# Output projection of the last feed-forward tiles lags by one more tile, with four slots for the transposed activations

**Profiler page.** How to read it: one execution, slowest core, us unless ns; L and a number is a source line. 1 busy time by engine, 2 the same in 40 slices (tenths; PEclk the granted TensorE clock), 3 DMA queues, 4 the chain that set the end, 5 groups by cost and what they waited for, 6 DMA issues and landing times.

```text
span 673.5 us, 9620 instructions; the slowest of 8 cores (668.3 to 673.5 us)
## 1 busy us (share of the span) xinstructions
PE 635.9 (94%) x2916; PEld 485.4 (72%) x2916; DVE 519.8 (77%) x473; ACT 473.3 (70%) x514; POOL 24.7 (4%) x39
## 2 busy tenths in 40 slices
PE   0899999989999999999999899999999999999994
PEld 0667777767777876777777677777777787677763
DVE  1688788868888378968788887887888738888884
ACT  3497677668777369767777977777877727877663
POOL 2200000010100010000000000000010000000000
PEclk9899999989999999999999999999999999999998
DMA  8979999999999669999999999999998966999970
GB/s 218 336 241 329 345 334 341 341 320 325 342 301 335 235 209 310 328 339 343 339 341 312 316 331 337 343 342 343 315 346 265 343 231 221 328 336 343 343 270 27
DMA packets 29856, 206.16 MB, mean 306 GB/s; under 512 B 3722, under 2 KB 3850, under 8 KB 5488
## 3 DMA queue, kind: packets, MB, share of 16 engines
q1 hardware_dynamic: 28032, 199.23, 88.3%
q0 software_dynamic: 1776, 6.31, 2.9%
HBM read 204.41 MB, written 1.12 MB: 305 GB/s over the span
## 4 chain that ended last, share of the span: by engine, by line
PE 75%; DMA 9%; ACT 7%; issue 5%; DVE 3%; ACTq 0%; SPq 0%; DVEq 0%
PE psum L761 22%; PE psum L765 22%; PE psum L762 22%; DMA raw<-in_weights 9%; PE psum L773 3%; ACT w_hi L454 2%; PE psum L931 2%; PE psum L918 2%; ACT w_hi L457 1%; DVE w_lo L614 1%; DVE w_lo L619 1%; PE psum L891 1%; ACT L513 1%; ACT gate L513 1%; DVE hidden L666 1%
## 5 line engine op out<-in xcount | busy, mean ns | idle before, releaser
L614 DVE TENSOR_TENSOR w_lo<-raw,w_hi 128x2048 fp32r<-128x2048 f32 x172 | 389.1, 2283 | 10.1 <-ACT w_hi L457 9.9
L457 ACT ACTIVATE w_hi<-raw 128x2048 fp32r<-128x2048 f32 x172 | 328.1, 1916 | 61.6 <-DMA raw<-in_weights 37.6
L761 PE MATMUL psum<-w_hi,x_hi 128*112 128x512 f32 x448 | 181.6, 405 | 1.1 <-ACT gate L543 1.0
L762 PE MATMUL psum<-w_hi,x_lo 128*112 128x512 f32 x448 | 175.9, 393 | 0.0
L765 PE MATMUL psum<-w_lo,x_hi 128*112 128x512 f32 x448 | 121.7, 393 | 0.3 <-DVE w_lo L614 0.3
L761 PEld LDWEIGHTS psum<-w_hi,x_hi 128*112 128x112 f32 x448 | 78.1, 174 | 28.2 <-issue 5.3
L761 PE MATMUL psum<-w_hi,y_hi 128*112 128x512 f32 x240 | 96.1, 400 | 0.6 <-DVE y_lo L619 0.6
L765 PEld LDWEIGHTS psum<-w_lo,x_hi 128*112 128x112 f32 x448 | 78.0, 174 | 25.4 <-issue 0.7
L762 PE MATMUL psum<-w_hi,y_lo 128*112 128x512 f32 x240 | 95.4, 398 | 0.0
L762 PEld LDWEIGHTS psum<-w_hi,x_lo 128*112 128x112 f32 x448 | 78.4, 175 | 22.4
L765 PE MATMUL psum<-w_lo,y_hi 128*112 128x512 f32 x240 | 75.6, 396 | 0.0
(11 more groups left out here) (98 smaller groups left out, 396.6 us busy)
## 6 DMA issues: line engine op xcount, KB each, us to landing
raw<-in_weights SPq DMA_DIRECT2D x188, 1024.0 KB, 11.5
cache_t<-in_cache_k_t POOLq DMA_DIRECT2D x2, 1024.0 KB, 12.1
rows_in<-in_cache_v POOLq DMA_DIRECT2D x2, 1024.0 KB, 14.3
rows_in<-in_mem_t SPq DMA_DIRECT2D x2, 512.0 KB, 9.8
pool_w<-in_pool_w POOLq DMA_DIRECT2D x2, 256.0 KB, 8.8
x<-in_x SPq DMA_DIRECT2D x1, 448.0 KB, 13.9
cache_t<-in_final_norm POOLq DMA_DIRECT2D x1, 448.0 KB, 5.0
out_y<-qp SPq DMA_DIRECT2D x2, 224.0 KB, 2.6
```

The lines of the kernel that those rows point to most:

```text
L457: last = act.activation(w_hi[:, i % N_SPLIT, :], raw[:, i % N_RAW, :], ACT.Copy)
L614: last = dve.tensor_tensor(w_lo[:, i % N_SPLIT, :], raw[:, i % N_RAW, :], w_hi[:, i % N_SPLIT, :].bitcast(f32), ALU.subtract)
L761: pe.matmul(out, a_hi, hi[:, cols], start=first, stop=False)
L762: pe.matmul(out, a_lo, hi[:, cols], start=False, stop=False)
```

**Starting point.**

- time before, median of 3 runs: 673.43 us (672.65 to 674.76)
- profiled execution, slowest core (core 1), span: 673.5 us
- spans of the 8 cores: 668.3 to 673.5 us
- mean granted TensorE clock of a core: 0.991 to 0.998
- TensorE matmuls busy: 635.9 us, 94%
- VectorE busy: 519.8 us, 77%
- ScalarE busy: 473.3 us, 70%
- read from HBM: 204.41 MB, 305 GB/s over the span
- chain that ended last: PE 75%, DMA 9%, ACT 7%, issue 5%, DVE 3%

**Reference program.**

```python
def swiglu_ffn(h, w_in, w_out):
    g, u = jnp.split(h @ w_in, 2, axis=-1)
    return (jax.nn.silu(g) * u) @ w_out

def layer(x, ...):                       # DEPTH = 2, D_MODEL = 1024, D_FF = 2816
    x = x + 0.5 * swiglu_ffn(rms_norm(x, ffn_norm[l, 0]), ffn_w_in[l, 0], ffn_w_out[l, 0])
    mix, conv_state, pool_state = token_mix(rms_norm(x, mix_norm[l]), ...)
    x = x + mix
    x = x + cross_attend(rms_norm(x, xattn_norm[l]), mk, mv, xattn_wq[l], xattn_wo[l])
    x = x + 0.5 * swiglu_ffn(rms_norm(x, ffn_norm[l, 1]), ffn_w_in[l, 1], ffn_w_out[l, 1])
```

**Modification.** At tile 9 no output projection is run any more; both that of tile 8 and that of tile 9 come behind the input projection of tile 10. The transpose of tile 10 stands between the two. The order of the weight units in memory, and the places of the splits, follow from the plan. The transposed activations get four slots in place of two (`y_hi` and `y_lo` in full in place of their first halves).

```diff
+H_SLOTS = 4
@@ ffn_steps: for j in range(1, NJ), behind the steps "in", f, j, 1
-        yield "out", f, j - 1, 0
-        if j == NJ - 1:
-            yield "turn_h", f, j
-        yield "out", f, j - 1, 1
+        if j < NJ - 2:
+            yield "out", f, j - 1, 0
+            yield "out", f, j - 1, 1
+    yield "out", f, NJ - 3, 0
+    yield "out", f, NJ - 3, 1
+    yield "turn_h", f, NJ - 1
+    yield "out", f, NJ - 2, 0
+    yield "out", f, NJ - 2, 1
     yield "out", f, NJ - 1, 0
     yield "out", f, NJ - 1, 1
@@ program
-        h_hi, h_lo = (y[:, 0:4, :].rearrange("p (j c) t -> p j (c t)", j=2) for y in (y_hi, y_lo))
+        h_hi, h_lo = (y[:, :, :].rearrange("p (j c) t -> p j (c t)", c=2) for y in (y_hi, y_lo))
...
-                    act.activation(h_hi[:, j % 2, :], turn_bank(t)[:, 0:2 * R], ACT.Copy).then_inc(turn_act, 1)
+                    act.activation(h_hi[:, j % H_SLOTS, :], turn_bank(t)[:, 0:2 * R], ACT.Copy).then_inc(turn_act, 1)
...
-                    rest(h_lo[:, j % 2, :], turn_bank(t)[:, 0:2 * R], h_hi[:, j % 2, :]).then_inc(turn_read, 1)
+                    rest(h_lo[:, j % H_SLOTS, :], turn_bank(t)[:, 0:2 * R], h_hi[:, j % H_SLOTS, :]).then_inc(turn_read, 1)
```

More of the change, by code:

```diff
@@ L830, in _ @@
                     wait_turn(pe, "turn_h", f, j)
-                    last = three_passes(i, [(acc(half)[0:R, :], h_hi[:, j % 2, c * R:(c + 1) * R], h_lo[:, j % 2, c * R:(c + 1) * R],
+                    last = three_passes(i, [(acc(half)[0:R, :], h_hi[:, j % H_SLOTS, c * R:(c + 1) * R], h_lo[:, j % H_SLOTS, c * R:(c + 1) * R],
                                              quarter(2 * half + c), j + c == 0, j == NJ - 1 and c == 1) for c in range(2)])
```

**Predicted.** TensorE was taken to bound the feed-forward blocks, with weights arriving barely as fast. Gains of 3.7 + 0.2 + 0.5 + 0.1 = 4.5 us, rounded to 4.2, gave 669.2 us, range 666.5 to 672.0.

**Outcome.** Change in run time: -0.33%.

The changed kernel takes 671.10 us (median of 10 runs, 669.78 to 672.40) beside 673.24 us for the kernel before, run at the same time. The ratio of the two is 0.9967, 95% interval 0.9957 to 0.9978: faster by 0.33%, 2.2 us. In some executions of any of these kernels the cores of a die run at a lower clock for a stretch and the time is some per cent longer; the ratios here, and the medians given with the experiments, leave those executions out. The profiled execution of the changed kernel has a slowest core of 669.6 us; that of before had 673.5 us, so the two traces stand 3.9 us apart, nearly twice as far as the medians. Part of what follows is about that difference.

What follows compares the result with a forecast made beforehand.

Steps and rivals of the forecast that it cites:

- The main cause: Ends of feed-forward blocks: half a unit (1.4 us) covers tile 10's gate and hidden; a full unit goes before the last transpose.
- the first block's term: End of first block: 2.4 us for the stop plus 1.7 us for the clock less 0.4 us given back, 3.7 us.
- slack in DMA: Mixer behind the first block: bytes and unit supply unchanged and DMA has slack, so the gain should last.
- The second and third end: Ends of the second and third feed-forward blocks: gains of 0.2 and 0.5 us.
- The fourth end: End of the last block: a new tile 9 wait eats what that end gains, net 0.1 us.
- 1.6 us wait for tile 9: Last block: a late weight split delays hidden of tile 9 to 653.7 us, its transpose due at 652.1 us.
- The way to a slower time: Tile 9 wait in all DMA-late blocks, 1.6 us in three, each with a clock drop: about 676 us; chance of slower 0.05.

**Why the prediction was right in direction and too large in size.**

The forecast was 669.2 us, 4.2 us less, in a range of 666.5 to 672.0; measured were 671.1 us and a gain of 2.2 us, ratio 0.9967 (0.9957 to 0.9978).

**The main cause holds.** The kernel is 2.2 us faster because TensorE stands less in front of the last transposes of blocks 2, 3 and 4 and starts sooner on the stages behind blocks 2 and 3; the first block adds nothing that whole runs can show. The last transpose of a feed-forward block had half a unit of matmuls, 1.4 us, to cover the gate and the product of tile 10; with a whole unit that wait is gone or smaller. In the last block, which has no kv unit, TensorE's idle time in front of that transpose went from 0.8 to 0.1 us (mean of the cores, first two traces). With the new order in blocks 2, 3 and 4 alone the kernel shows a ratio of 0.9959 (0.9935 to 0.9983), which holds the whole effect. Against the kernel before profiled on the same chip, the ends of these blocks give 0.32, 0.45 and 0.54 us, mean of the cores, and the stages behind the second and third give another 0.28 and 0.24 us: 1.8 us, where whole runs of the full change show 2.2. The 0.54 us is the least sure of these, as two traces of the unchanged kernel differ by 0.4 us at that end; but in every trace the old order takes longer there (20.92 to 22.28 us) than the new order does on the same chip (20.38 us on one, 20.91 and 21.08 us on the other).

**The step that failed is the first block's term.** The prediction had 2.4 us for the stop, 1.7 us for a lower clock after it, and 0.4 us given back, 3.7 us in all. With the new order in the first block alone, the kernel has a ratio of 0.9998 (0.9977 to 1.0020): no gain that can be measured, and at most 1.6 us. Two things were wrong with the term.
- It was read from one core of one execution. The trace of before has a stop of 2.29 us on its slowest core and half clock behind such a stop on three cores of eight. The kernel before profiled again has no fall of the clock there; its first block ends in 20.94 us instead of 22.24 us, against 20.25 us with the change. On the mean of the cores the place is worth 0.7 us by that trace and 2.0 us by the first one, not 3.7. The size of that stop hangs on when the kv unit lands: on the slowest core of the first trace its split began at 137.79 us after a wait for DMA, on the same core in the second at 134.50 us without one.
- It does not last. On the slowest core the first two traces do show a gain of the size that was forecast, 24.33 us against 20.22 us for the end of the block, but the stage behind it went from 101.20 to 103.76 us. The prediction said that the mixer behind the first block has slack in DMA. It has not at its start: from 134 to 150 us the DMA engines are busy for 0.99 to 1.01 of the time on every core, before and after. TensorE leaves the first block earlier, but ScalarE's splits of the mixer's third and fourth unit begin at 148.3 and 151.7 us with the change, no earlier than the 146.6 and 151.5 us of the kernel before profiled again. On the slowest core `x_hi` stands behind such a split, which had waited 1.07 us for its unit, and TensorE stops 2.0 us for `x_lo`. The stage behind the first block takes 102.46 us where it took 101.86 and 102.08 us. Block 1 and that stage together are 122.7 us with the change and 122.8 us when only block 1 keeps its old order; the two traces of the kernel before have 123.0 and 124.1 us. So the first block gave between 0.1 and 1.4 us, depending on the execution it is compared with.

"Perfetto Trace Analysis" in the Trainium skill, section "Engine Utilization", puts a core's HBM peak at 358 GB/s; the trace agrees that little is left here, as the slices of the profile of before stand at 320 to 345 GB/s from 50 us to the end of the first feed-forward block. The first block ends in such a stretch, and a TensorE that goes faster there meets the next weights sooner.

**The second and third end** were put at 0.2 and 0.5 us and measured 0.32 and 0.45 us (mean of the cores, same chip). These terms were right.

**The step left out** is the residual add. In the kernel before, VectorE's split of the kv unit ran until just before the add, 463.15 + 2.73 = 465.88 us with the add at 465.79 us; after the change the add finds VectorE idle for 0.75 us. The stages behind blocks 2 and 3 are 0.28 and 0.24 us shorter, and the prediction had nothing there. When ScalarE's kv split was put late by hand, behind the gate and `h_hi`, while the transpose kept its half unit of cover, the add came so late that TensorE waited 6.6 us for it in three places, its clock fell to half for 3.4 us behind some of these waits, and the kernel was slower, 1.0084 (1.0051 to 1.0117). With the change, the extra unit of matmuls is a place where the kv split fits: behind the gate, and ahead of the add. How much each of the two, the cover and the place of the split, gives in blocks 2 and 3 was not separated.

**The fourth end** was put at 0.1 us and gave 0.54 us against the kernel before on the chip of the later runs, 0.88 us between the first two traces. The forecast of a 1.6 us wait for tile 9 had the right mechanism, and its size hangs on when a weight unit lands. In the first trace with the change it was small. On the slowest core after the change no wait for tile 9 is seen; over the eight cores the step in front of that transpose is 3.05 us where undisturbed ones take 2.76 us, a mean of 0.3 us more, at most 0.8. On the slower of the two chips used for the experiments it was there: with the same order of work, the split ahead of the gate of tile 9 waited for its unit, and the step takes 3.87 us, a mean of 1.1 us more, at most 1.8. One core of that trace, TensorE's transpose of tile 9 and ScalarE's split and gate before it:

```profile
650.34 1.92 ACT L463 ACTIVATE w_hi<-raw 128x2048 fp32r<-128x2048 f32 x1 [1.04 <-DMA raw<-in_weights]
652.16 0.45 ACT L519 ACTIVATE gate<-psum,rstd 112x256 f32<-112x256 f32 x1
653.43 0.38 PE L779 MATMUL psum<-mats,hidden 112*128 112x112 f32 x2 [1.64 <-DVE hidden L672]
```

Even so that end took 21.08 us, less than the 21.73 and 22.28 us of two kernels with the old order there on that chip.

**The way to a slower time** (the tile 9 wait in three blocks, each with a fall of the clock, 676 us) did not come: the ends of blocks 2 and 3 are 19.80 and 20.22 us, the step ahead of tile 9's transpose there takes 2.76 us on every core, and no core's clock falls at a block's end ahead of the last. By the prediction's own terms, 3 times 1.6 + 1.7 us less 6.1 us of gains (its sum of 4.5 us with the last block's wait taken out), this way would have ended nearer 677 us.

**That 671.1 us lies in the range is in part luck.** Of the 4.5 us of the forecast sum, 3.7 stood on the first block, which gave 0.1 to 1.4 us; the other three ends were put at 0.8 us and gave 1.3, and the stages behind two of them, put at nothing, gave 0.5.

**The four slots** for the transposed activations change nothing that shows: with two of them in the new order the ratio is 0.9973 (0.9945 to 1.0002), and with four on the same chip 0.9971 (0.9957 to 0.9985).

**What to carry to other kernels.**

A stop on the slowest core of one trace is a sample, most of all when it hangs on the landing of a DMA; compare the same step on all cores before it becomes a term of a sum. Time saved on the busiest engine in a stretch where weights arrive barely in time is kept only up to the next unit that is late, so look at when the following units land, not at the mean rate of the stage. When matmuls are moved to cover a chain, look at what the in-order queues of the helper engines put there: a split that leaves one path may land in front of another, as it did in front of the residual add.

**What the runs showed of the hardware.**

The kernel before took 673.1, 678.6 and 673.7 us (medians) in three groups of runs on at least two chips, while steps without waits agree to about 0.01 us between traces (the mixer's sixth unit, 3.02 or 3.03 us in all nine). On the slowest of these chips weights came later: with the changed order, the mixer's second unit was split from 145.4 us on in one trace there and from 142.7 us on in the first trace, and the end of the first block took 20.95 and 20.99 us in place of 20.25 us. TensorE's clock fell to 1.2 GHz at places that differed from core to core and from execution to execution: around 142 us on three cores of the first trace, after stops of 2.0 to 2.4 us, and on no core there in the second trace of the same kernel, where the stops were 1.1 us at most. Between 372 and 376 us all eight cores of the first trace stopped for 2.07 to 2.09 us; the clock fell on two of them and stayed at 2.4 GHz on six.
